# A hybrid retention and sparse attention step: the sample's index sums ahead of the last prompt tile's second selection

## The chip, the cores and the metric

The kernel runs on one core of one Trainium2 chip. A core has TensorE (PE; its weight loads are listed apart as PEld), VectorE (DVE), ScalarE (ACT), GpSimd (POOL) and SyncE (SP), which run side by side, each through its own instructions in program order, and wait for each other on semaphores. The metric is device time in microseconds, the median of several runs.

## The reference, cut to what matters

One layer takes 1024 prompt rows and 64 sample rows (with a cache of 1024 keys). After a normalisation and one input projection there are two branches: retention (rq, rk, rv and a gate rg) and sparse attention (aq, ak, av and a gate ag), in which an indexer (iq, ik and eight weights iw) picks 256 keys for each query:

```python
logits = relu(einsum('bqhd,bld->bqhl', qi, ki))
index = einsum('bqhl,bqh->bql', logits, wi)
index = where(admissible, index, -inf)
top_val, sel = top_k(index, topk)          # topk = 256
s = einsum('bqkgd,bqnkd->bqkgn', qg, kg) * hd ** -0.5   # over the gathered keys
o = einsum('bqkgn,bqnkd->bqkgd', softmax(s), vg)
```

Attention has 8 heads on 2 key heads, the indexer 8 heads. Both branches are gated, mixed by an output projection and normalised.

## The kernel before, in words

The rows are cut into nine tiles of up to 128: prompt tiles 0 to 7 and tile 8, `SAMPLE`, which holds the 64 sample rows twice, so that one row set of 128 carries two heads at a time and four passes do for eight heads. Tile t has 128(t + 1) keys, the sample 1088. There are three phases: "A" (index, selection and attention, up to about 450 us), "R" (retention) and "O" (gates and output projection).

**Phase A.** Each engine has a loop over t in its own block: the index of tile t, then `attend(t - 1)`, then the attention queries of tile t are turned (`turn_aq`). So the attention of a tile runs one step behind its index. `index_order(t)` and `attention_order(t)` write out the order of the steps, and each engine goes through the same lists and does its part of each step.

**Index.** For every head and every chunk of keys (for the sample four passes of three chunks: 384, 384 and 320) PE multiplies turned queries with turned keys into a bank of PSUM (lines 958 and 959), ACT applies relu in place (line 1314), and DVE adds the bank, weighted, to `idx` (lines 1542 and 1545), which drains the bank. `idx` is one buffer for all tiles. For the sample two halves of rows still have to be added: PE multiplies `idx` with a fold matrix (line 950), ACT copies the result back into `idx` (line 1320).

**Selection.** ACT sums `idx` and its squares (lines 1325 and 1327, with `work` as the unused output), POOL makes a first threshold of them in eleven small steps (`guess_threshold`, lines 1986 to 1996), and DVE counts the keys above it in `work` and moves it, five times (`search`, line 1564), between the scores of the attention of the tile before. `keep` and two `complete` steps (lines 1597 and 1599: the eight largest, then taken out) finish it, and `choose` writes the mask `bias` (line 1621). The second `complete` and `choose` are the end of DVE's `attend`. Should the threshold be far off, `choose` copies `idx` to `work` and sorts from there.

**Attention.** Per head: PE makes the scores in one bank per chunk (lines 1014 and 1015), DVE adds `bias` and takes the minimum (line 1709), ACT takes the exponential (line 1261), PE turns the result (line 1020), ACT copies it (line 1272), PE multiplies with the values (line 1031). The scores of two heads are made ahead of the first exponential. Before a head's scores can be used for t, `bias` of t and the turned queries `aqT` must be there: ACT makes their high halves (line 1175), DVE the low ones (`lo_queries`, line 1499), which drains their bank.

**Projections.** A projection is 24 matmuls of 512 columns (`PRODUCTS`, line 870). In prompt tiles the projection `aq` of the attention queries is spread between the matmuls of the index. For the sample it stands in `attend(7)`: in `attention_order(7)` after the scores of heads 0 and 1 and the first two exponentials. ACT copies it out at the same place (line 1218), POOL rotates it. After the loop, PE's block has three steps in this order: `turn_queries("turn_aq", 8, aq_row)`, `project_r("q", 0, True)`, which is the first projection of phase R, and `attend(8)`.

**Banks.** PSUM has eight banks. `take` hands them out when the program is written: a key without a fixed bank gets `turn[0] % among`, and `turn[0]` grows by one. `among` is 7 in phase A (5 for the steps within `attend(8)`); bank 7 is for the attended values and for `aq` of the prompt tiles. Before PE fills a bank it waits until the drains of all its earlier uses are counted (`wait_free`). Phase R has fixed banks: `R_BANK = {"q": 5, "k": 6, "v": 2, "kv": 3, "out": 4, "turn_q": 0, "turn_k": 1, "scores": 7}`.

**Weights.** Weights stand in four slots, each with a high and a low half of 8 rows k (`w_hi`, `w_lo`). `items` is the order in which they are loaded over three stages by SP, rounded by ACT (line 1170) and split by DVE (line 1455). Slot 0 holds `iq` and then `rk`, slot 2 `aq` and then `rv`. `late_at` puts 7 of the 16 items of `rk` and `rv` into `attend(7)` and 9 into `attend(8)`.

Of the kernel before, what the change touches and what calls it, by code (L numbers as in the profile page):

```python
# [173 lines left out]
def index_order(t):  # L174


    order, steps = [], [("index", h, c) for h in range(heads_of(t)) for c in range(len(chunks_of(t)))]
    before = done = AHEAD.get(t, 0)
    spread = -(-len(steps) * 3 // 4)
    for i, step in enumerate(steps):  # L180
        order.append(step)
        if i < spread and t != SAMPLE and before < PRODUCTS:
            upto = before + (PRODUCTS - before) * (i + 1) // spread
            order.append(("aq", done, upto))
            done = upto
# [19 lines left out]
def searched(t):  # L205

    return keys_of(t) > TOPK
# [59 lines left out]
def hybrid_stream_step(nc, x_prompt, x_sample, state_ret, cache_k, cache_v, cache_kidx, norm_g, w_in,  # L267
# [20 lines left out]
    with ExitStack() as ctx:  # L288
# [10 lines left out]
        SLOTS = 4  # L299
        where_slots, w_bytes = place[0], KD * BW * 4  # L300
# [46 lines left out]
        idx = sb("idx", [P, NK])  # L347
        work = sb("work", [P, NK + 8])
# [11 lines left out]
        ao = probs[0][:, 0:BW]  # L360

# [112 lines left out]
        def take_attention(t):  # L474

            among = NB - 3 if t == SAMPLE else NB - 1
            for step in attention_order(t):
                if step[:2] == ("between", "turn"):
                    take_turned(step[2])
                elif step[0] == "between" and step[1] in ("ci", "ck"):  # L480
                    for key in cached_banks(*step[1:]):
                        take(key, among=among)
                elif step[0] == "between" and step[1] not in ("weights", "rk", "angles"):
                    take((step[1], "A", step[2]))
                elif step[0] in ("score", "turn"):
                    take((*step, t), among=among)
            take(("attended", t), NB - 1)
# [12 lines left out]
        for t in range(TILES):  # L500
            if t != SAMPLE:
                take(("aq", "A", t), NB - 1)
            for kind, *step in index_order(t):
                if kind == "index":
                    take(("index", *step, t))
                elif kind == "x":
                    take_x(step[0])
                elif kind == "fold":
                    take(("fold", step[1]))
            if t:  # L510
                take_attention(t - 1)
            else:
                take_rows(1)
            take(("turn_aq", "A", t))
# [134 lines left out]
        def slot_items(slot, what):  # L649
# [4 lines left out]
                 + slot_items(0, "rk") + slot_items(2, "rv") + slot_items(1, "rg")  # L654
# [34 lines left out]
        late = [(w, k) for w in ("rk", "rv") for k in range(KD)]  # L689
# [10 lines left out]
        def _(sp):  # L700
# [108 lines left out]
            for i in range(item_no["rk", 0], item_no["rk", STAGES]):  # L809
                load(i)  # L810
            load_turned("R", 0)
            load_cached_keys(0)
            for k in range(STAGES, KD):
                load(item_no["rk", k])
            load_cached_keys(1)
            for i in range(item_no["rv", 0], item_no["rg", STAGES]):
                load(i)
# [24 lines left out]
        def _(pe):  # L842
# [88 lines left out]
            def index(t):  # L931
# [7 lines left out]
                for kind, h, c in index_order(t):  # L939
# [5 lines left out]
                    if kind == "fold":  # L945
# [4 lines left out]
                        pe.matmul(of(("fold", c))[:, 0:b - a], fold_t[:], idx[:, a:b], start=True, stop=True)\  # L950
# [29 lines left out]
            def between(name, t):  # L980
# [7 lines left out]
                elif name == "aq":  # L988
                    project("aq", "aq", "A", t, False)
# [170 lines left out]
        def _(act):  # L1160
# [140 lines left out]
            for t in range(TILES):  # L1301
# [13 lines left out]
                if searched(t):  # L1315
                    n = keys_of(t)
                    if t == SAMPLE:
                        for c, (a, b) in enumerate(chunks_of(t)):
                            wait_filled(act, ("fold", c))
                            act.copy(idx[:, a:b], of(("fold", c))[:, 0:b - a]).then_inc(*drains(("fold", c)))  # L1320
# [4 lines left out]
                    act.activation(work[:, 0:n], idx[:, 0:n], ACT.Identity, accum_out=total).then_inc(index_summed, 1)  # L1325
                    act.wait_ge(index_summed, 2 * no + 1)
                    act.activation(work[:, 0:n], idx[:, 0:n], ACT.Square, accum_out=squares)\
# [121 lines left out]
        def _(dve):  # L1449
# [80 lines left out]
            def add_index(t):  # L1530

                dve.wait_ge(kv_roped, t + 1)
                for kind, h, c in index_order(t):
# [7 lines left out]
                    if h == 0:  # L1541
                        ins = dve.tensor_scalar(idx[:, a:b], of(key)[:, 0:b - a], iw_s[:, 0:1], None, ALU.mult)
                    else:
                        wait_drained(dve, ("index", h - 1, c, t))
                        ins = dve.scalar_tensor_tensor(out=idx[:, a:b], in0=of(key)[:, 0:b - a],  # L1545
                                                       scalar=iw_s[:, h:h + 1], in1=idx[:, a:b],
# [8 lines left out]
            def search(t, i):  # L1555
# [8 lines left out]
                step(dve.tensor_scalar(work[:, 0:n], idx[:, 0:n], above, None, ALU.is_gt, ALU.add, accum_out=seen))  # L1564
# [18 lines left out]
            def keep(t):  # L1583
# [4 lines left out]
                step(dve.scalar_tensor_tensor(out=work[:, 0:n], in0=work[:, 0:n], scalar=TAKEN, in1=idx[:, 0:n],  # L1588
# [12 lines left out]
            def choose(t):  # L1601
# [9 lines left out]
                with dve.If(off > 0):  # L1611
                    dve.sem_clear(whole_step)
                    dve.tensor_copy(work[:, 0:n], idx[:, 0:n]).then_inc(whole_step, 1)
# [76 lines left out]
            def attend(t):  # L1690
# [58 lines left out]
            for t in range(TILES):  # L1749
                add_index(t)  # L1750
                if t:
# [408 lines left out]
```

## Time and profile before

| | us |
|---|---|
| median of 3 runs | 864.31 (864.25 to 864.48) |
| the profiled execution | 860.57 |
| its span | 859.0 |
| PE busy | 775.1 (90%) |
| DVE busy | 481.3 (56%) |
| ACT busy | 337.2 (39%) |
| POOL busy | 170.2 (20%) |
| mean granted TensorE clock | 0.971 |

The profile is that of one execution. Busy time is the sum of an engine's instructions; a matmul's end is modelled, so a busy PE is not PE at its peak. The granted clock is 1.00 at 2.4 GHz and 0.50 at 1.2 GHz. All times in the rows are microseconds from the span's start.

### The profile page before, as it was taken

The page shows a single profiled execution, that of the slowest core. Times are in us where ns is not written, and L with a number is a line of the kernel's source. Part 1 is how long each engine was busy: PE and PEld are TensorE (multiplying, and loading weights), DVE is VectorE, ACT ScalarE, POOL GpSimd, SP SyncE. Part 2 cuts the span into 40 slices and gives each one's busy share as a digit, 9 for nine tenths or more (in the row PEclk, how much of TensorE's full clock was granted, in tenths as well). Part 3 has the DMA queues.
Part 4 walks back from the last instruction along what each step waited for, and adds up shares of the span by engine and source line. Part 5 has one row for each costly group of instructions (what it writes and reads, how often), then busy time and mean ns, then how long its engine had stood idle before and what let it go on. Part 6 is the DMA issues. An engine that isn't in the chain of part 4 may idle for free.

```text
span 859.0 us, 12294 instructions
## 1 busy us (share of the span) xinstructions
PE 775.1 (90%) x4165; PEld 652.7 (76%) x4165; DVE 481.3 (56%) x1189; ACT 337.2 (39%) x755; POOL 170.2 (20%) x364
## 2 busy tenths in 40 slices
PE   4899998899989999798897999999999999999993
PEld 3788877777877878677785888888777788888872
DVE  6543687878788897869753433333256533232334
ACT  5655555757566575566462111111235211001110
POOL 1332314040312113010103222222231111011111
PEclk9998989999999999989999899999999999999997
DMA  9521020212103011021534312121456533333331
GB/s 280 178 95 39 24 100 27 87 33 75 38 21 135 8 56 35 26 70 50 157 123 128 93 68 67 67 67 67 153 166 210 173 98 102 116 103 122 122 98 37
DMA packets 35903, 79.80 MB, mean 93 GB/s; under 512 B 12688, under 2 KB 13856, under 8 KB 34576
## 3 DMA queue, kind: packets, MB, share of 16 engines
q1 hardware_dynamic: 28880, 59.55, 22.0%
q0 software_dynamic: 6544, 19.57, 7.1%
q8 instruction: 25, 0.41, 0.2%
q14 instruction: 22, 0.18, 0.1%
q10 hardware_dynamic: 432, 0.09, 0.1%
HBM read 58.67 MB, written 20.53 MB: 92 GB/s over the span
## 4 chain that ended last, share of the span: by engine, by line
PE 57%; DVE 19%; DMA 7%; issue 7%; ACT 6%; POOL 2%; SPq 0%; DVEq 0%; POOLq 0%; ACTq 0%
PE bank L870 38%; PE bank L1031 3%; DVE probs L1709 3%; DVE w_lo L1455 3%; PE bank L889 2%; PE bank L1020 2%; DVE work L1564 2%; DMA xT<-turned_x 2%; PE bank L902 2%; DMA stage<-in_w_out 2%; ACT pT L1272 1%; DMA turned_x<-xT 1%; PE bank L958 1%; PE bank L959 1%; DVE idx L1545 1%
## 5 line engine op out<-in xcount | busy, mean ns | idle before, releaser
L870 PE MATMUL bank<-w_hi,xT 128*128 128x512 f32 (+1 forms) x1072 | 346.2, 391 | 8.7 <-DVE xT L1491 5.4
L870 PEld LDWEIGHTS bank<-w_hi,xT 128*128 128x128 f32 x1072 | 201.3, 190 | 53.3 <-DMA xT<-turned_x 5.2
L870 PE MATMUL bank<-w_lo,xT 128*128 128x512 f32 (+1 forms) x536 | 207.1, 386 | 0.0
L870 PEld LDWEIGHTS bank<-w_lo,xT 128*128 128x128 f32 x536 | 102.2, 191 | 17.0
L1031 PE MATMUL bank<-v_sb,pT 128*128 128x64 f32 x648 | 90.6, 279 | 7.7 <-ACT pT L1272 7.3
L1031 PEld LDWEIGHTS bank<-v_sb,pT 128*128 128x128 f32 x648 | 84.1, 198 | 14.1 <-ACT pT L1272 13.2
L870 PE MATMUL bank<-w_hi,mT 128*128 128x512 f32 x256 | 82.2, 396 | 2.4 <-issue 2.0
L1272 ACT COPY pT<-bank 128x512 f32<-128x512 f32 (+3 forms) x104 | 49.6, 490 | 66.0 <-PE bank L1020 65.2
L1020 PE MATMUL bank<-ident,probs 128*128 128x128 f32 x324 | 55.6, 284 | 16.7 <-ACT probs L1261 16.6
L1261 ACT ACTIVATE probs<-probs,low 128x128 f32<-128x128 f32 (+8 forms) x68 | 54.5, 802 | 40.9 <-DVE low L1709 40.7
L870 PEld LDWEIGHTS bank<-w_hi,mT 128*128 128x128 f32 x256 | 48.2, 188 | 14.7 <-issue 2.4
L1020 PEld LDWEIGHTS bank<-ident,probs 128*128 128x128 f32 x324 | 39.7, 148 | 25.6 <-ACT probs L1261 23.3
L1314 ACT ACTIVATE bank<-bank 128x384 f32<-128x384 f32 (+5 forms) x108 | 48.7, 479 | 25.1 <-PE bank L959 24.6
L1545 DVE SCALAR_TENSOR_TENSOR idx<-bank,iw_s,idx 128x384 f32<-128x384 f32 (+5 forms) x93 | 52.0, 610 | 5.7 <-ACT bank L1314 3.7
L1175 ACT CAST mT<-bank 128x512 fp32r<-128x512 f32 (+1 forms) x18 | 9.3, 566 | 114.1 <-PE bank L902 104.6
L1373 ACT ACTIVATE ro<-bank 128x128 f32<-128x128 f32 x36 | 9.5, 278 | 104.8 <-PE bank L1097 104.8
L870 PE MATMUL bank<-w_lo,mT 128*128 128x512 f32 x128 | 50.5, 395 | 0.0
L1709 DVE CUSTOM_DVE_ANT_0 probs<-bank,bias 128x384 f32<-128x384 f32 (+5 forms) x68 | 36.4, 540 | 22.2 <-PE bank L1015 21.1
L958 PE MATMUL bank<-kiT_hi,w_lo 128*128 128x384 f32 (+5 forms) x108 | 39.2, 366 | 8.9 <-DVE w_hi L1499 4.4
L1014 PE MATMUL bank<-kT_hi,w_hi 128*128 128x384 f32 (+5 forms) x108 | 41.0, 382 | 1.2 <-DVE w_hi L1499 1.1
L1665 DVE TENSOR_TENSOR rq_row<-bank,rot_r 128x512 f32<-128x512 f32 x9 | 6.2, 691 | 60.2 <-PE bank L870 45.6
L1455 DVE SCALAR_TENSOR_TENSOR w_lo<-stage,g_in,w_hi 128x512 fp32r<-128x512 f32 x40 | 29.0, 764 | 16.4 <-ACT w_hi L1170 16.1
(208 smaller groups left out, 1211.0 us busy)
## 6 DMA issues: line engine op xcount, KB each, us to landing
xT<-turned_x SPq DMA_DIRECT2D x34, 512.0 KB, 4.5
stage<-in_w_in SPq DMA_DIRECT2D x40, 256.0 KB, 3.1
turned_x<-xT SPq DMA_DIRECT2D x9, 1024.0 KB, 5.3
xin<-in_x_prompt SPq DMA_DIRECT2D x16, 256.0 KB, 3.9
y_row<-in_x_prompt SPq DMA_DIRECT2D x16, 256.0 KB, 5.1
stage<-in_w_out SPq DMA_DIRECT2D x16, 256.0 KB, 3.0
out<-y_row POOLq DMA_DIRECT2D x16, 256.0 KB, 2.4
early<-in_w_in SPq DMA_DIRECT2D x3, 1024.0 KB, 7.5
```

The source lines that it names most:

```text
L870: mm = pe.matmul(out, (lo if which == 2 else hi)[:, k, :], (w_lo if which == 1 else w_hi)[slot][:, k, 0:width], start=(i == 0), stop=(i == ...
L889: mm = pe.matmul(of(key)[:], both, w[slot][:, k, :], start=(k == 0 and which == 0), stop=(k == KD - 1 and which == 1))
L958: pe.matmul(out, iqT[:, h, :], kiT_hi[:, a:b], start=True, stop=False)
L1014: pe.matmul(out, aqT[:, h, :], kT_hi[:, kv, a:b], start=True, stop=False)
L1020: mm = pe.transpose(of(key)[0:rows, j * P:(j + 1) * P], probs_of(t, h)[:, blk * P:blk * P + rows], ident[:])
L1031: mm = pe.matmul(of(("attended", t))[:, h * HD:(h + 1) * HD], pT[group_no[t, h, n] % 2][0:rows, j, :], v_sb[0:rows, blk, kv * HD:(kv + 1) ...
L1261: act.activation(probs_of(t, h)[:, 0:keys_of(t)], probs_of(t, h)[:, 0:keys_of(t)], ACT.Exp, bias=low[:, h, g:g + 1], scale=-1.0, accum_out ...
L1272: ins = act.copy(pT[n % 2][:, 0:len(full), :], of(key)[:, 0:len(full) * P].rearrange("p (j n) -> p j n", n=P))
L1314: act.activation(of(key)[:, 0:b - a], of(key)[:, 0:b - a], ACT.Relu).then_inc(relued, 1)
L1455: dve.scalar_tensor_tensor(out=w_lo[SLOT[w]][:, k, 0:WIDTH[w]], in0=raw(i)[:, 0:WIDTH[w]], scalar=g[:, k:k + 1], in1=w_hi[SLOT[w]][:, k, 0 ...
L1545: ins = dve.scalar_tensor_tensor(out=idx[:, a:b], in0=of(key)[:, 0:b - a], scalar=iw_s[:, h:h + 1], in1=idx[:, a:b], op0=ALU.mult, op1=ALU ...
L1709: dve.tensor_tensor_reduce(out=probs_of(t, h)[:, a:b], in0=of(key)[:, 0:b - a], in1=bias[:, a:b], scale=-float(HD) ** -0.5, scalar=low[:, ...
```

## The change

The sample's index sums go to a buffer of their own, `idx_s`, which lies over rows 5 to 7 of the low half of weight slot 0; `unused`, the place for ACT's unused output, lies over the same rows of its high half. DVE's second `complete` and `choose` for tile 7 move out of `attend(6)`: they now come behind `add_index(8)`. PE's projection `aq` of the sample moves out of `attend(7)` to between the index matmuls and the folds of the sample, and its output goes to bank 7 instead of one of the seven in rotation. ACT's copy of it stays where it was. In the order of loads, rows 5 to 7 of `rk` change places with rows 0 and 1 of `rv`.

```diff
     if t == SAMPLE:
+        order.append(("aq", 0, PRODUCTS))
         order += [("fold", 0, c) for c in range(len(chunks_of(t)))]
...
+        LATE_ROW = 5
...
+        idx_s, unused = (sb(n, [P, NK], at=[where_slots + s * w_bytes + LATE_ROW * BW * 4])
+                         for n, s in (("idx_s", SLOTS), ("unused", 0)))
...
+        def idx_of(t):
+
+            return idx_s if t == SAMPLE else idx
...
-                elif step[0] == "between" and step[1] not in ("weights", "rk", "angles"):
+                elif step[0] == "between" and step[1] not in ("weights", "rk", "angles", "aq"):
                     take((step[1], "A", step[2]))
...
         for t in range(TILES):
-            if t != SAMPLE:
-                take(("aq", "A", t), NB - 1)
+            take(("aq", "A", t), NB - 1)
...
-                 + slot_items(0, "rk") + slot_items(2, "rv") + slot_items(1, "rg")
+                 + slot_items(0, "rk")[:LATE_ROW] + slot_items(2, "rv")[:2]
+                 + slot_items(0, "rk")[LATE_ROW:] + slot_items(2, "rv")[2:] + slot_items(1, "rg")
...
-        late = [(w, k) for w in ("rk", "rv") for k in range(KD)]
+        first_late = item_no["rk", 0]
+        late = [item[1:] for item in items[first_late:first_late + 2 * KD]]
...
-                        pe.matmul(of(("fold", c))[:, 0:b - a], fold_t[:], idx[:, a:b], start=True, stop=True)\
+                        pe.matmul(of(("fold", c))[:, 0:b - a], fold_t[:], idx_s[:, a:b], start=True, stop=True)\
...
-                elif name == "aq":
-                    project("aq", "aq", "A", t, False)
...
-                            act.copy(idx[:, a:b], of(("fold", c))[:, 0:b - a]).then_inc(*drains(("fold", c)))
+                            act.copy(idx_s[:, a:b], of(("fold", c))[:, 0:b - a]).then_inc(*drains(("fold", c)))
...
-                    act.activation(work[:, 0:n], idx[:, 0:n], ACT.Identity, accum_out=total).then_inc(index_summed, 1)
+                    out = unused if t == SAMPLE else work
+                    act.activation(out[:, 0:n], idx_of(t)[:, 0:n], ACT.Identity, accum_out=total)\
+                       .then_inc(index_summed, 1)
...
-                if t != SAMPLE and searched(t + 1):
-                    complete(t + 1, 8)
-                if t != SAMPLE:
-                    wait_drained(dve, last_score(t, heads - 1))
-                    choose(t + 1)
+                if t not in (NT - 2, SAMPLE):
+                    finish_choice(t + 1)
+
+            def finish_choice(t):
+
+                if searched(t):
+                    complete(t, 8)
+                wait_drained(dve, last_score(t - 1, heads_of(t - 1) - 1))
+                choose(t)
...
             for t in range(TILES):
                 add_index(t)
+                if t == SAMPLE:
+                    finish_choice(NT - 1)
                 if t:
                     attend(t - 1)
```

In DVE's `add_index`, `search`, `keep` and `choose`, and in ACT's sum of squares, `idx` becomes `idx_of(t)`. SP's loads of these weights follow the new order, by item numbers instead of by names.

## Rows read from the trace of the kernel before

**Rows 1.** The page, chain that ended last, by engine.

```profile
PE 57%; DVE 19%; DMA 7%; issue 7%; ACT 6%; POOL 2%; SPq 0%; DVEq 0%; POOLq 0%; ACTq 0%
```

**Rows 2.** Timeline of DVE, 357 to 384: start, us, engine, line, operation, [idle before <-releaser].

```profile
357.86 0.22 DVE L1596 TENSOR_SCALAR drop<-cst,found 128x8 f32<-128x8 f32 x1
...
362.56 1.39 DVE L1499 TENSOR_TENSOR w_hi<-bank,w_hi 64x512 fp32r<-64x512 f32 x2
...
363.98 1.60 DVE L1542 TENSOR_SCALAR idx<-bank,iw_s 128x384 f32<-128x384 f32 x3
...
365.50 4.61 DVE L1545 SCALAR_TENSOR_TENSOR idx<-bank,iw_s,idx 128x384 f32<-128x384 f32 x9
...
373.39 0.69 DVE L1709 CUSTOM_DVE_ANT_0 probs<-bank,bias 128x512 f32<-128x512 f32 x1 [3.29 <-PE bank L1015]
...
379.41 1.34 DVE L1564 TENSOR_SCALAR_CACHE_REDUCE work<-idx,found 128x1088 f32<-128x1088 f32 x1 [2.87 <-POOL found L1996]
...
383.10 0.69 DVE L1709 CUSTOM_DVE_ANT_0 probs<-bank,bias 128x512 f32<-128x512 f32 x1 [1.18 <-PE bank L1015]
```

**Rows 3.** Timeline of PE, 364 to 373.

```profile
364.00 0.69 PE L958 MATMUL bank<-kiT_hi,w_lo 128*128 128x384 f32 x1 [4.43 <-DVE w_hi L1499]
...
369.18 3.57 PE L950 MATMUL bank<-idx,fold_t 128*128 128x384 f32 x6 [1.17 <-DVE idx L1545]
```

**Rows 4.** Timeline of ACT, 357 to 381.

```profile
357.62 1.19 ACT L1175 CAST w_hi<-bank 64x512 fp32r<-64x512 f32 x2 [1.42 <-PE bank L902]
...
370.86 0.48 ACT L1320 COPY idx<-bank 128x384 f32<-128x384 f32 x1 [2.39 <-PE bank L950]
...
372.19 0.48 ACT L1320 COPY idx<-bank 128x384 f32<-128x384 f32 x1 [0.85 <-PE bank L950]
...
372.84 0.43 ACT L1320 COPY idx<-bank 128x320 f32<-128x320 f32 x1 [0.17 <-PE bank L950]
...
375.65 1.14 ACT L1261 ACTIVATE probs<-probs,low 128x1024 f32<-128x1024 f32 x1
...
380.71 1.08 ACT L1272 COPY pT<-bank 128x512 f32<-128x512 f32 x2
```

**Rows 5.** Windows: stretch, length, busy by engine (instructions), PEclk, DMA share, GB/s.

```profile
361.00:362.00 1.00, 0.00 (x0) 0.00 (x0) 0.17 (x1) 0.12 (x1) 0.00 (x0) 0.98 0.00 0
...
372.00:373.00 1.00, 1.00 (x5) 0.79 (x4) 0.00 (x0) 0.64 (x2) 0.00 (x0) 0.90 0.00 0
...
381.00:421.00 40.00, 34.59 (x249) 30.46 (x249) 35.03 (x85) 22.18 (x39) 5.80 (x11) 1.00 0.45 124
...
421.00:450.00 29.00, 27.82 (x180) 24.12 (x179) 16.64 (x42) 18.09 (x33) 0.12 (x1) 1.00 0.36 114
...
478.00:479.00 1.00, 1.00 (x6) 0.82 (x5) 0.23 (x1) 0.00 (x0) 0.74 (x1) 0.99 0.44 131
```

**Rows 6.** Timeline of PE, 413 to 473.

```profile
413.05 0.61 PE L902 MATMUL bank<-ident,aq_row 128*128 128x128 f32 x4
...
413.42 0.48 PE L870 MATMUL bank<-w_hi,xT 128*128 128x512 f32 x1
...
420.34 0.44 PE L1014 MATMUL bank<-kT_hi,w_hi 128*128 128x384 f32 x1 [1.09 <-DVE w_hi L1499]
...
439.23 0.48 PE L870 MATMUL bank<-w_hi,xT 128*128 128x512 f32 x1
...
462.52 1.16 PE L1080 MATMUL bank<-rv_row,kd_row 128*128 128x128 f32 x8 [2.19 <-POOL kd_row L2046]
...
472.21 0.76 PE L1096 MATMUL bank<-state,rqdT 128*128 128x128 f32 x2 [2.94 <-DVE rsT L1768]
```

**Rows 7.** Timeline of DVE, 419 to 436.

```profile
419.43 0.86 DVE L1499 TENSOR_TENSOR w_hi<-bank,w_hi 64x256 fp32r<-64x256 f32 x2
...
434.86 1.41 DVE L1455 SCALAR_TENSOR_TENSOR w_lo<-stage,g_in,w_hi 128x512 fp32r<-128x512 f32 x2
```

**Rows 8.** Timeline of POOL, around 450.

```profile
450.54 2.46 POOL L2006 DMA_DIRECT2D attended<-probs  x4 [29.42 <-DVE probs L1726]
```

More of the change, by code:

```diff
@@ L808, in _ @@
             store_turned(SAMPLE)
-            for i in range(item_no["rk", 0], item_no["rk", STAGES]):
+            for i in range(first_late, first_late + STAGES):
                 load(i)
@@ L812, in _ @@
             load_cached_keys(0)
-            for k in range(STAGES, KD):
-                load(item_no["rk", k])
+            for i in range(first_late + STAGES, first_late + KD):
+                load(i)
             load_cached_keys(1)
-            for i in range(item_no["rv", 0], item_no["rg", STAGES]):
+            for i in range(first_late + KD, item_no["rg", STAGES]):
                 load(i)
@@ L1324, in _ @@
                     no = len([x for x in range(t) if searched(x)])
-                    act.activation(work[:, 0:n], idx[:, 0:n], ACT.Identity, accum_out=total).then_inc(index_summed, 1)
+                    out = unused if t == SAMPLE else work
+                    act.activation(out[:, 0:n], idx_of(t)[:, 0:n], ACT.Identity, accum_out=total)\
+                       .then_inc(index_summed, 1)
                     act.wait_ge(index_summed, 2 * no + 1)
-                    act.activation(work[:, 0:n], idx[:, 0:n], ACT.Square, accum_out=squares)\
+                    act.activation(out[:, 0:n], idx_of(t)[:, 0:n], ACT.Square, accum_out=squares)\
                        .then_inc(index_summed, 1)
@@ L1541, in add_index @@
                     if h == 0:
-                        ins = dve.tensor_scalar(idx[:, a:b], of(key)[:, 0:b - a], iw_s[:, 0:1], None, ALU.mult)
+                        ins = dve.tensor_scalar(idx_of(t)[:, a:b], of(key)[:, 0:b - a], iw_s[:, 0:1], None, ALU.mult)
                     else:
                         wait_drained(dve, ("index", h - 1, c, t))
-                        ins = dve.scalar_tensor_tensor(out=idx[:, a:b], in0=of(key)[:, 0:b - a],
-                                                       scalar=iw_s[:, h:h + 1], in1=idx[:, a:b],
+                        ins = dve.scalar_tensor_tensor(out=idx_of(t)[:, a:b], in0=of(key)[:, 0:b - a],
+                                                       scalar=iw_s[:, h:h + 1], in1=idx_of(t)[:, a:b],
                                                        op0=ALU.mult, op1=ALU.add)
@@ L1563, in search @@
                 now, was = counted(t, i)
-                step(dve.tensor_scalar(work[:, 0:n], idx[:, 0:n], above, None, ALU.is_gt, ALU.add, accum_out=seen))
+                step(dve.tensor_scalar(work[:, 0:n], idx_of(t)[:, 0:n], above, None, ALU.is_gt, ALU.add, accum_out=seen))
                 step(dve.tensor_scalar(now, seen, -AIM, None, ALU.add))
@@ L1587, in keep @@
                 step(dve.memset(work[:, n:n + 8], TAKEN))
-                step(dve.scalar_tensor_tensor(out=work[:, 0:n], in0=work[:, 0:n], scalar=TAKEN, in1=idx[:, 0:n],
+                step(dve.scalar_tensor_tensor(out=work[:, 0:n], in0=work[:, 0:n], scalar=TAKEN, in1=idx_of(t)[:, 0:n],
                                               op0=ALU.mult, op1=ALU.add))
@@ L1612, in choose @@
                     dve.sem_clear(whole_step)
-                    dve.tensor_copy(work[:, 0:n], idx[:, 0:n]).then_inc(whole_step, 1)
+                    dve.tensor_copy(work[:, 0:n], idx_of(t)[:, 0:n]).then_inc(whole_step, 1)
                     dve.wait_ge(whole_step, 1)
```

## The prediction, made before the changed kernel ran

> **What bounds the kernel now.** I read the chain that ended last, then the timelines of each engine around the sample's index, then the windows with the granted clock. PE makes 57% of the chain and DVE 19% [rows 1]. After about 475 us the work is phases R and O, which the change does not touch; what it does there is to start them earlier or later. So the question is when the sample's attention ends and POOL can store it, 450.54 now [rows 8]; everything after moves with it, one for one, as far as I can see.
>
> Before that there are three places that matter.
>
> First, 357 to 373. DVE begins the second selection of tile 7 at 357.86 and comes to the low halves of the turned queries at 362.56: 4.7 us [rows 2]. PE has by then issued six of the twelve index chunks, in six of the seven rotating banks; the seventh is the one of `turn_aq` 7, which those low halves drain, and PE stands for 4.43 us [rows 3]. Its clock falls during that pause (0.98 in 361 to 362, and half after it) and is back only at 372.1 (0.90 in 372 to 373) [rows 5]. DVE sums the index from 363.98 to 370.1, then the folds, ACT's sums and POOL's guess follow.
>
> Second, 373 to 383. The first scores of tile 7 reach DVE at 373.39, ACT's first exponential starts at 375.65 only because its index sums stand ahead of it, DVE's first count waits until 379.41 for POOL, and its third head's scores until 383.10 for PE, which has made the 24 matmuls of `aq` meanwhile [rows 2, 4].
>
> Third, 383 to 421: DVE is the limit (35.03 us busy of 40 between 381 and 421, with PE at 34.59 in it at full clock) [rows 5]. What is won at 383.10 should therefore arrive undiminished at the end of `choose(8)`, where DVE makes the low query halves, 419.43 plus 0.86 = 420.29 [rows 7]. While DVE chooses, PE turns the sample's queries at 413.05 and fills its time with the first projection of phase R, from 413.42; the scores follow at 420.34 after 1.09 us of idleness, so it ended at 419.25 [rows 6].
>
> **The index sums ahead of the selection.** DVE's low halves need ACT's high ones, which start at 357.62 with 0.6 us each [rows 4]. So they run from about 358.3 to 359.7 instead of ending at 363.95. PE's pause shrinks from 4.43 us to some tenths, and the clock should stay up. DVE's twelve sums take 1.52 + 4.61 = 6.13 us [rows 2]: 359.7 to 365.8. PE's last chunk needs the bank of the fifth drained (five of twelve sums, 2.6 us in): PE ends the index at about 362.65.
>
> **The `aq` projection moved.** 24 matmuls took 413.42 to 419.25, less 0.25 of tail: 5.6 us [rows 6]. From 362.65 they end at 368.25. The sums are done at 365.8, so the folds wait 2.4 us for PE: this is a new cost, and I count it in. ACT's copies of the folds began at 370.86, 372.19 and 372.84, so a fold takes 1.33 us at half clock and 0.65 at full [rows 4]; three at full clock from 368.25, with 0.3 of latency, put the last copy at 370.5, against 372.84: 2.3 us earlier. The sums and POOL's guess hang on this copy, so ACT's exponentials start at 373.3 and DVE's first count at 377.1, ending at 379.6 (2.5 us of steps). The second selection, 4.7 us from 365.8, ends at 370.5, and PE's first scores are there at 371.1; hence it costs nothing, but with only 0.6 us to spare.
>
> Removing `aq` from behind the scores takes the cover away from PE there: it then stands idle from 372.5 to 374.6 for the exponential, and again for ACT's copies, which come at 376.1 instead of 380.71 [rows 4]. The third head's scores are then ready for DVE at 378.5, before DVE wants them at 379.6. DVE gets them 3.5 us before 383.10. Bounds: 2.3 (only what the folds win, if PE's 1.18 us stay) and 4.6 (all that ACT's copies win). I take 3.5, since DVE's own queue sets it. The low query halves of the sample then end at 416.8.
>
> **The bank of the turned queries.** This is the part that decides. `aq` 8 no longer takes a place in the rotation, so every key after it moves by one. I counted the takes: `turn_aq` 7 is take 319 (bank 4, from 319 mod 7), which agrees with PE's 4.43 us at the seventh chunk [rows 3]. From there to `turn_aq` 8 come 12 index chunks, 3 folds, 16 scores, 16 turned groups, 2 banks of cached keys and `aq`: now take 370, bank 6. Without `aq` it is take 369, bank 5. And bank 5 is the fixed bank of phase R's q projection, which PE issues straight after turning the queries. Today it starts at 413.42 with no wait. Changed, `wait_free` holds it until DVE has made the low halves from that same bank, and `attend(8)` is queued behind it on PE: scores, turned cached keys, all heads; ACT and DVE wait for those in turn.
>
> So PE turns the queries at 409.5, stands until 416.8, and makes the projection in the open. At full clock that is 5.6 us. But the pause is 6.9 us; in one of 4.43 the clock fell [rows 3, 5], and after the pause of 2.94 us before 472.21 it was back only at 478.0, 5.8 us later (0.99 in 478 to 479) [rows 5, 6]. After 364.00 it took 8.1 us. I take 5.8 us at half clock, in which 2.9 us of work is done, so 2.9 us are lost, less some where weight loads overlap: 2.7. Ends: 0 and, with the whole projection at half clock, 5.6. The projection ends at 416.8 + 5.6 + 2.7 = 425.1, and the scores start there instead of at 420.34: 4.8 us later.
>
> Two rules of the Trainium skill bear on this. In "PSUM — Partial Sum Buffer", PSUM bank collisions, PSUM is to be guarded bank by bank with semaphores, and another bank is to be used while one is read. By it the wait cannot simply be dropped; the kernel's own count is such a guard, and rows 3 show one of its waits, so the trace agrees. The same page (Engine vs sequencer instructions) says matmuls start in program order, so the scores would not overtake the projection; no row here shows this for a held projection. With scores overtaking, the sum would be that of the second rival.
>
> **The other edits.** The bank numbers of the rest move alike, and the steps in between keep their distance in the rotation or lose one place of seven; each earlier user there is at least five fills old. `idx_s` over rows 5 to 7 of slot 0 costs nothing, as the iq projection of the sample is over by then. `rk` 5 to 7 are split in `attend(8)`'s heads 0 and 1, the last at 434.86 plus 1.41, and PE wants them at 439.23 [rows 6, 7]: 3 us of cover; without it up to one split, 0.75 us. SP's reload of xT comes earlier, once `aq` is made, and delays no load that has less than several us to spare. All else on POOL and SP keeps its order.
>
> **Sum.** -3.5 + 5.6 + 2.7 = +4.8 us on the way to 450.54. Against the profiled execution's 860.57 that is 865.4; on the median, 864.31, which lies 3.7 us above it, 869.1.
>
> **Rivals.**
> 1. The wait on bank 5 does not arise or is over at once (my count is off by one, or the bank's drains are reached earlier). Then only the first part is left, faster: 864.31 - 3.5 = 860.8. For it: the trace hides bank numbers. Against it: the count fits the wait at 364.00. It decides at whether the first matmul of the q projection has a wait for L1499 before it.
> 2. The projection is held, but the delay is partly swallowed in `attend(8)`, since heads wait there for exponentials anyway, or the gain is above 3.5: 864.31 - 3.5 + 4.15 = 865.0 if half of the 8.3 us is swallowed. Against it: between 421 and 450 PE is busy for 27.82 of 29 us [rows 5], so it can make up 1.2 us at most.
> 3. The clock stays at full through PE's pause: 866.4. The pause of 2.19 us before 462.52 left it up, but 6.9 us is longer than any pause that did.
> 4. The gain is lost too: PE's new idle of 2.1 us at 372.5 brings the clock down, or the folds come late, so that DVE starts its third head hardly earlier: 864.31 + 8.3 = 872.6. Against it: again the 2.19 us that left the clock alone [rows 6]; and at half clock PE would still have the third head ready near 379.9.
>
> **Chances.** The forecast 0.68 (its own range 867.5 to 871.5), rival 1 0.13, rival 2 0.08, rival 3 0.05, rival 4 0.06. Under 0.2% (1.7 us) this kernel's times can hardly be told apart. Slower: forecast, 3 and 4, 0.79. Within: most of rival 2, 0.07. Faster: rival 1 and the rest, 0.14. The range takes rival 3 and half of rival 2 in, and the upper side up to the projection wholly at half clock with a smaller gain: 864.6 to 872.2.
>
> **What would show it.** Right: no 4.43 us pause of PE near 360 and a clock of 1.00 there; `choose(7)` behind the sums, near 370; DVE's third head at about 379.6; PE idle for some 7 us near 410 to 417 ahead of L870, released by DVE L1499, with a clock of 0.50 after it; scores of the sample near 425; POOL's store near 455.3. Wrong: a q projection straight after the turned queries, or scores of the sample before 422.

## The result, and the profile after

| | before | after |
|---|---|---|
| median of 20 runs each, us | 862.17 (856.13 to 864.75) | 866.61 (861.54 to 871.29) |
| the profiled execution, us | 860.57 | 862.77 |
| its span, us | 859.0 | 861.2 |
| mean granted clock | 0.971 | 0.973 |

The ratio of after to before is 1.0053, with a 95% interval of 1.0032 to 1.0073: the changed kernel is 4.6 us slower (2.8 to 6.3). Forecast were 4.8 us on 864.31, which gives 869.1. The change came out as forecast; the absolute time, 866.61, lies 2.5 us under it, because the kernel before has a median of 862.17 over 20 runs and not the 864.31 of its first three. (Here and below a gain or loss in us is the ratio's distance from 1 times the median of before beside it; the difference of the two medians can stand a microsecond or so off it.) The two profiled executions are only 2.2 us apart; where the rest is, stands below.

The two executions don't reach attention 6 at the same time: DVE's last product of it (line 1726, after 1735) starts at 357.25 before and at 355.90 after. So I count from that event, written R, in every kernel. In the kernel before it is this line:

```profile
357.25 0.69 DVE L1726 TENSOR_TENSOR probs<-bank,rden 128x512 f32<-128x512 f32 x1 [0.70 <-PE bank L1031]
```

DVE after, in the same form as [rows 2] and [rows 7]: the last product of attention 6, the index sums (first three), the second selection, the first score of tile 7, the first count, the third head's first score, the low halves of the sample's queries, the sample's first score.

```profile
355.90 0.69 DVE L1735 TENSOR_TENSOR probs<-bank,rden 128x512 f32<-128x512 f32 x1 [0.70 <-PE bank L1038]
...
358.30 1.60 DVE L1551 TENSOR_SCALAR idx_s<-bank,iw_s 128x384 f32<-128x384 f32 x3
...
364.47 0.23 DVE L1605 TENSOR_SCALAR drop<-cst,found 128x8 f32<-128x8 f32 x1
...
369.61 0.69 DVE L1718 CUSTOM_DVE_ANT_0 probs<-bank,bias 128x512 f32<-128x512 f32 x1 [0.84 <-PE bank L1022]
...
375.63 1.35 DVE L1573 TENSOR_SCALAR_CACHE_REDUCE work<-idx_s,found 128x1088 f32<-128x1088 f32 x1 [2.88 <-POOL found L2011]
...
378.29 0.69 DVE L1718 CUSTOM_DVE_ANT_0 probs<-bank,bias 128x512 f32<-128x512 f32 x1 [0.42 <-PE bank L1022]
...
414.58 0.86 DVE L1508 TENSOR_TENSOR w_hi<-bank,w_hi 64x256 fp32r<-64x256 f32 x2
...
424.54 0.56 DVE L1718 CUSTOM_DVE_ANT_0 probs<-bank,bias 128x384 f32<-128x384 f32 x1 [9.10 <-PE bank L1022]
```

The sums stand ahead of the selection and go to `idx_s`. The third head's score comes at R + 22.39 (378.29 - 355.90); in [rows 2] it is R + 25.85 (383.10 - 357.25): 3.46 us won. The low halves come at R + 58.68, against 62.18 in [rows 7]: still 3.50 us won. The sample's first score comes at R + 68.64, against 63.85 (421.10, from 420.34 in [rows 6] and DVE's delay): 4.8 us lost. All that was lost lies in DVE's 9.10 us of idleness between the last two lines.

PE after, as in [rows 3] and [rows 6]: first matmul of `aq`, the folds, the turns of head 0, the sample's queries turned, the first and the last matmul of the q projection, the sample's scores.

```profile
361.40 0.39 PE L879 MATMUL bank<-w_hi,xT 128*128 128x512 f32 x1
...
366.98 1.99 PE L959 MATMUL bank<-idx_s,fold_t 128*128 128x384 f32 x6
...
373.14 1.52 PE L1027 MATMUL bank<-ident,probs 128*128 128x128 f32 x8 [2.31 <-ACT probs L1268]
...
408.25 0.61 PE L911 MATMUL bank<-ident,aq_row 128*128 128x128 f32 x4
...
415.49 0.80 PE L879 MATMUL bank<-w_hi,xT 128*128 128x512 f32 x1 [6.64 <-DVE w_hi L1508]
...
423.65 0.39 PE L879 MATMUL bank<-w_hi,xT 128*128 128x512 f32 x1
...
423.88 0.34 PE L1021 MATMUL bank<-kT_hi,w_hi 128*128 128x384 f32 x1
```

The pause of 4.43 us is gone, `aq` and the folds follow the index without a gap. Then the reader sees the line that decides: 6.64 us of idleness before L879, released by DVE w_hi L1508, which are the low halves. Before, this projection ran from 413.42 with no wait [rows 6]. From 415.49 to 423.88 it takes 8.39 us.

The granted clock after (stretch, length, busy by engine, PEclk third from the end), as in [rows 5]:

```profile
361.00:362.00 1.00, 1.00 (x6) 0.91 (x6) 1.00 (x3) 1.00 (x3) 0.00 (x0) 1.00 0.03 8
...
373.00:374.00 1.00, 0.85 (x6) 0.86 (x7) 0.00 (x0) 1.00 (x2) 0.83 (x3) 0.82 1.09 188
...
411.00:412.00 1.00, 0.00 (x0) 0.00 (x0) 0.93 (x4) 0.00 (x0) 0.99 (x2) 0.60 1.14 312
...
415.00:416.00 1.00, 0.51 (x1) 0.50 (x2) 0.43 (x1) 0.00 (x0) 0.27 (x1) 0.50 0.97 332
...
421.00:422.00 1.00, 1.00 (x4) 0.79 (x4) 0.00 (x0) 0.00 (x0) 0.00 (x0) 0.78 0.00 0
...
422.00:423.00 1.00, 1.00 (x6) 0.79 (x5) 0.00 (x0) 0.00 (x0) 0.00 (x0) 1.00 0.00 0
```

It is full at 361, where it was about to fall before. It falls half a microsecond behind PE's pause of 2.31 us (PE resumes at 373.14, the clock falls at 373.6: 0.82 in 373 to 374), and again within the pause of 6.64 us (0.60 in 411 to 412). It is back at 421.4, 5.9 us after PE resumed.

POOL after, as in [rows 8]: the stores of the sample's rows, and its next work.

```profile
454.28 2.46 POOL L2021 DMA_DIRECT2D attended<-probs  x4 [38.01 <-DVE probs L1735]
...
464.18 1.03 POOL L2061 TENSOR_TENSOR kd_row<-rk_row,cst 128x512 f32<-128x512 f32 x1 [7.44 <-issue]
```

And in the kernel before, the same next work of POOL, and DVE's first work behind the attention, which waits for angles that POOL loads after kd_row:

```profile
461.44 1.03 POOL L2046 TENSOR_TENSOR kd_row<-rk_row,cst 128x512 f32<-128x512 f32 x1 [8.45 <-issue]
...
469.20 0.69 DVE L1665 TENSOR_TENSOR rq_row<-bank,rot_r 128x512 f32<-128x512 f32 x1 [14.50 <-issue]
```

The stores start at R + 98.38, against 93.29: 5.1 us later. But POOL's idleness behind them is 7.44 us here and was 8.45 us in the kernel before, and the retention hangs on it (PE's product at 462.52 [rows 6] waits for kd_row); that takes 1.0 of the 5.1 us back in this one pair of executions. The earlier R takes another 1.35. What is left, 2.7, is 0.5 us from the 2.2 of the spans, which I don't follow further. In the single profiles of the other kernels below in which kd_row follows the stores, this idleness is 7.95 to 9.73 us, so it says nothing about the change. This, and the clock's stretches at half speed, which lie differently in each execution, make single executions of one kernel differ by microseconds (861.54 to 871.29 for the changed kernel); the medians decide.

### The profile page after: what moved, and what is told of

Same layout as the page of the kernel before. It is cut to its first block, busy times and chain, and to the rows that moved or that the text cites. A ratio compares the mean times of both kernels' runs of the same rounds, so it can differ in the third digit from the quotient of the medians.

```text
span 861.2 us, 12317 instructions
## 1 busy us (share of the span) xinstructions
PE 774.5 (90%) x4165; PEld 650.5 (76%) x4165; DVE 481.4 (56%) x1189; ACT 335.4 (39%) x755; POOL 170.1 (20%) x364
## 4 chain that ended last, share of the span: by engine, by line
PE 57%; DVE 19%; ACT 7%; issue 7%; DMA 6%; POOL 2%; SPq 0%; DVEq 0%; ACTq 0%; POOLq 0%
PE bank L879 40%; PE bank L1038 3%; DVE probs L1718 3%; DVE w_lo L1464 3%; PE bank L898 2%; DVE work L1573 2%; PE bank L1027 2%; DMA xT<-turned_x 2%; PE bank L911 2%; DMA stage<-in_w_out 2%; ACT pT L1279 1%; DMA turned_x<-xT 1%; ACT w_hi L1177 1%; PE bank L967 1%; ACT probs L1268 1%
## 5 line engine op out<-in xcount | busy, mean ns | idle before, releaser
L879 PE MATMUL bank<-w_hi,xT 128*128 128x512 f32 (+1 forms) x1072 | 349.5, 395 | 15.3 <-DVE w_hi L1508 6.6
L879 PEld LDWEIGHTS bank<-w_hi,xT 128*128 128x128 f32 x1072 | 203.2, 192 | 61.5 <-DVE w_hi L1508 6.9
L879 PE MATMUL bank<-w_lo,xT 128*128 128x512 f32 (+1 forms) x536 | 209.0, 390 | 0.0
L879 PEld LDWEIGHTS bank<-w_lo,xT 128*128 128x128 f32 x536 | 103.2, 192 | 17.5
L879 PE MATMUL bank<-w_hi,mT 128*128 128x512 f32 x256 | 82.1, 396 | 2.8 <-issue 2.5
L879 PEld LDWEIGHTS bank<-w_hi,mT 128*128 128x128 f32 x256 | 48.2, 188 | 14.8 <-issue 2.9
L879 PE MATMUL bank<-w_lo,mT 128*128 128x512 f32 x128 | 50.5, 395 | 0.0
L1554 DVE SCALAR_TENSOR_TENSOR idx<-bank,iw_s,idx 128x384 f32<-128x384 f32 (+5 forms) x84 | 47.3, 610 | 5.2 <-ACT bank L1321 3.1
```

The source lines that it names most:

```text
L879: mm = pe.matmul(out, (lo if which == 2 else hi)[:, k, :], (w_lo if which == 1 else w_hi)[slot][:, k, 0:width], start=(i == 0), stop=(i == ...
L1554: ins = dve.scalar_tensor_tensor(out=idx_of(t)[:, a:b], in0=of(key)[:, 0:b - a], scalar=iw_s[:, h:h + 1], in1=idx_of(t)[:, a:b], op0=ALU.m ...
```

## The experiments

### The bank, apart again

```diff
+            if t == SAMPLE:
+                turn[0] += 1
             take(("turn_aq", "A", t))
```

> The changed kernel with one edit: the rotation skips one place before the sample's turned queries, so that they come to bank 6 again and no longer share bank 5 with phase R's q projection. Theory A (the shared bank holds the projection, which costs 5.6 us in the open and some 2.7 us of clock): PE starts the projection right behind the turned queries, the gain of 3.5 us ahead of it stays, and the kernel is 3.5 us faster than before (ratio about 0.996), some 8 us faster than the changed one. Theory B (the loss comes from the moved aq projection, which holds the folds and leaves PE without cover behind the scores): nothing changes, 4 us slower than before.

Measured: 857.64 us against 861.13, ratio 0.9958 (0.9930 to 0.9986), 3.6 us faster than before. PE around the q projection:

```profile
410.05 0.48 PE L881 MATMUL bank<-w_hi,xT 128*128 128x512 f32 x1
...
416.94 0.44 PE L1023 MATMUL bank<-kT_hi,w_hi 128*128 128x384 f32 x1 [1.07 <-DVE w_hi L1510]
```

The projection starts right behind the turned queries, and the scores wait 1.07 us for the low halves, as in [rows 6]. The third head comes at R + 22.40, as in the changed kernel, the sample's first score at R + 60.38. The edit moves the turned queries by one bank; the banks of `attend(8)` behind them in the rotation move along. So theory B falls: with `aq` moved and the banks apart the kernel wins. The shared bank costs the changed kernel 0.95% (1.0053 less 0.9958), 8.2 us, and in the two traces the sample's first score lies 8.26 us apart (R + 68.64 and R + 60.38). Forecast were 5.6 + 2.7 = 8.3. (Whether `aq` had to move is another question; a kernel below puts it.)

### The shared bank put into the kernel before

```diff
-            take(("turn_aq", "A", t))
+            take(("turn_aq", "A", t), 5 if t == SAMPLE else None)
```

> The kernel before with one edit: the sample's turned queries are put in bank 5, nothing else. Theory A: PE stands from about 413.6 to 420.3, then 24 matmuls in 8.3 us, scores of the sample 8.3 us later than now: ratio 1.0096, 870.5 us against 862.2. Theory B: the sharing costs under 1 us, ratio 1.000 to 1.001.

Measured: 868.64 us against 861.13, ratio 1.0071 (1.0038 to 1.0104). PE around the q projection:

```profile
413.95 0.60 PE L902 MATMUL bank<-ident,aq_row 128*128 128x128 f32 x4
...
420.59 0.79 PE L870 MATMUL bank<-w_hi,xT 128*128 128x512 f32 x1 [6.04 <-DVE w_hi L1499]
...
428.01 0.34 PE L1014 MATMUL bank<-kT_hi,w_hi 128*128 128x384 f32 x1
```

6.04 us of pause, then 7.4 us of projection (420.59 to 428.01), with nothing else of the change in the kernel but that `attend(8)` starts its rotation one bank earlier. The sample's first score is at R + 71.82 against 63.85, 8.0 us later; the timed difference, 6.1 us, lies somewhat below, and its interval (3.3 to 9.0) holds both. The clock was back earlier here than in the changed kernel (after 3.9 us instead of 5.9), which makes the projection 1.0 us shorter; on the other side the first head of tile 7 came 0.7 us later in this execution. The forecast, 8.3 us and 1.0096, lies inside the interval too, near its upper end.

### The pause filled

```diff
+            def keep_warm(n):
+                key = ("k", "R", 0)
+                wait_free(pe, key)
+                for i in range(n):
+                    w = w_hi[SLOT["rq"]][:, i % KD, :]
+                    pe.matmul(of(key)[:], w[:, 0:P], w, start=True, stop=True)
...
+            keep_warm(24)
             project_r("q", 0, True)
```

> The changed kernel with 24 matmuls of 512 columns (their result is not used) on PE between the turned queries and the q projection, into a bank that is free, 5.6 us at full clock in a pause of 6.6. Theory A: the clock stays at 1.00, the projection takes 5.6 us instead of 8.3, and the kernel is 2 us slower than before (ratio 1.0024) and 2.7 us faster than the changed one. If the clock is no part of the loss: as the changed one, 4.5 us slower than before (1.005). If the fillers run into the end of the pause, up to 0.5 us are lost again.

Measured: 863.21 us against 861.13, ratio 1.0020 (0.9997 to 1.0043). PE: the queries turned, the first matmul of the projection, behind the fillers, and its last.

```profile
410.66 0.60 PE L911 MATMUL bank<-ident,aq_row 128*128 128x128 f32 x4
...
417.94 0.51 PE L879 MATMUL bank<-w_hi,xT 128*128 128x512 f32 x1 [1.19 <-DVE w_hi L1517]
...
423.39 0.40 PE L879 MATMUL bank<-w_hi,xT 128*128 128x512 f32 x1
```

The projection takes 417.94 to 423.62, 5.7 us, where it took 8.4: the clock was 2.7 us of the loss in these two traces, as forecast (the medians say 2.8, with intervals that overlap). The sample's first score is at R + 65.97, 2.7 us ahead of the changed kernel. What remains against the kernel before is 5.6 us of projection less 3.5 us of gain.

### The `aq` projection left where it was

```diff
-        order.append(("aq", 0, PRODUCTS))
...
+                elif name == "aq":
+                    project("aq", "aq", "A", t, False)
```

The bank is again taken from the rotation, so that the turned queries stand in bank 6.

> The changed kernel with the aq projection left in the attention of tile 7, in the rotation, as before; the index sums in their own buffer ahead of the second selection stay. The turned queries are then in bank 6. By my steps the folds start at 365.8 instead of 368.25 and POOL's guess is up to 2.4 us earlier than in the changed kernel; DVE's third head starts near 378.3, 4.8 us before the kernel before: ratio 0.9944 to 0.996. The rival (the aq projection has to move for the gain to come, since PE would pause before the folds, fall to half clock and make aq slowly): 0 to 2 us faster than before, 0.998 to 1.000.

Measured: 855.97 us against 861.13, ratio 0.9926 (0.9900 to 0.9953): 6.4 us faster than before. PE's folds, and DVE's first count and third head:

```profile
365.74 3.68 PE L959 MATMUL bank<-idx_s,fold_t 128*128 128x384 f32 x6 [1.93 <-DVE idx_s L1556]
...
376.08 1.35 DVE L1575 TENSOR_SCALAR_CACHE_REDUCE work<-idx_s,found 128x1088 f32<-128x1088 f32 x1 [1.89 <-POOL found L2013]
...
379.79 0.69 DVE L1720 CUSTOM_DVE_ANT_0 probs<-bank,bias 128x512 f32<-128x512 f32 x1 [1.19 <-PE bank L1024]
```

The folds start at R + 7.61, where they started at R + 11.08 in the changed kernel behind `aq`. The third head comes at R + 21.66 (22.39 changed), and PE is what it waits for now (1.19 us). In this execution the clock fell in the 1.93 us before the folds (they take 3.68 us, against 1.99 in the changed kernel). So the move of `aq` was not needed for the gain. Its cover, the pause between index and folds, is too small to pay for the wait of the folds. I had forecast the third head 4.8 us earlier than before and a ratio of 0.9944 to 0.996; this trace has it 4.2 us earlier, while the timing says 6.4 us (4.0 to 8.6). The profiled execution is the longest of the nine, and one in which the clock fell; two kernels below, where it stayed, have the third head near R + 20.1, 5.75 us earlier than before.

### The selection left where it was

```diff
-                if t not in (NT - 2, SAMPLE):
+                if t != SAMPLE:
...
-                if t == SAMPLE:
-                    finish_choice(NT - 1)
```

With the banks apart, this leaves only the move of `aq`.

> The changed kernel with DVE's second selection of tile 7 back in its old place ahead of the sample's index sums, and with the turned queries of the sample in bank 6; so of the change only the move of the aq projection is left. Theory A (the move by itself costs, it is the sums' place that wins): PE pauses 4.4 us and falls to half clock again, makes aq at half clock behind the index, the folds start near 375.5 instead of 369.2, DVE's third head some 3.5 us later than before: ratio 1.004. The rival (the aq projection's new place wins something by itself, since it no longer stands between scores and values): 0.997 to 1.000.

Measured: 863.28 us against 861.86, ratio 1.0019 (0.9994 to 1.0044). PE's first index chunk behind the pause, its folds, and DVE's third head:

```profile
363.95 0.69 PE L969 MATMUL bank<-kiT_hi,w_lo 128*128 128x384 f32 x1 [4.43 <-DVE w_hi L1510]
...
373.82 1.99 PE L961 MATMUL bank<-idx_s,fold_t 128*128 128x384 f32 x6
...
384.80 0.69 DVE L1720 CUSTOM_DVE_ANT_0 probs<-bank,bias 128x512 f32<-128x512 f32 x1
```

The pause of 4.43 us is there again, and the folds come at R + 16.63 instead of 11.93 [rows 3]. The third head is at R + 27.61, 1.8 us later than before, not 3.5. Direction right, size half: I had `aq` run at half clock, and in this execution the clock was back 1.0 us after the projection began (`aq` from 367.75, the clock low from 362 to 368.8), so that the folds ran at full clock too. The interval touches 1, so that the timed loss is likely but not certain.

### A third of `aq` ahead of the folds

```diff
-            order.append(("aq", 0, PRODUCTS))
+            order.append(("aq", 0, PRODUCTS // 3))
...
+                elif name == "aq":
+                    project("aq", "aq", "A", t, False, (PRODUCTS // 3, PRODUCTS))
```

> The changed kernel with the turned queries of the sample in bank 6 and only 8 of the 24 matmuls of aq ahead of the folds; 16 stand where all stood before. Theory A: 1.9 us of aq fill PE's pause before the folds, so it keeps its clock, and the rest ends at about the time that the first exponential is there; the folds no longer wait for PE. From DVE's last product of attention 6 to its third head of tile 7: 25.85 us in the kernel before, 22.4 in the changed one, 20.0 here. Ratio 0.993. If the clock falls in the pause after all, 21.5 and 0.995.

Measured: 855.62 us against 861.86, ratio 0.9920 (0.9891 to 0.9948). PE's folds, DVE's first count and third head:

```profile
366.13 2.10 PE L961 MATMUL bank<-idx_s,fold_t 128*128 128x384 f32 x6
...
374.88 1.35 DVE L1577 TENSOR_SCALAR_CACHE_REDUCE work<-idx_s,found 128x1088 f32<-128x1088 f32 x1 [0.29 <-POOL found L2015]
...
378.63 0.69 DVE L1722 CUSTOM_DVE_ANT_0 probs<-bank,bias 128x512 f32<-128x512 f32 x1 [1.19 <-PE bank L1026]
```

The folds have no wait and take 2.10 us, the third head comes at R + 20.11: forecast 20.0. Against `aq` left whole (0.9926) this is no difference that the timing can tell. The next kernel, with `aq` whole, shows why: in its execution the clock did not fall before the folds, and its third head came at R + 20.10 as well. The third only keeps PE from a pause that cost 1.6 us in the one profiled execution in which the clock fell.

### POOL's stores later

POOL is the same in the kernels before and after, but what it does behind the sample's attention came up with each profile above. So I tried it by itself.

```diff
-            store_attended(SAMPLE)
+            wait_drained(pool, ("attended", SAMPLE))
             pool.wait_ge(r_early_in, R_EARLY)
             decay_rows(0, 0)
+            load_angles(1)
+            store_attended(SAMPLE)
...
-            load_angles(1)
             retain_tile(0)
```

On the kernel with `aq` left:

> The kernel with aq left in the attention of tile 7 (turned queries in bank 6), and with POOL's first step of phase R (kd_row) and its load of the angles ahead of its four stores of the sample's attended rows. Theory C (POOL's 7 to 10 us without work between those stores and kd_row come from the stores, and DVE's 14.4 us pause behind it hangs on them): kd_row starts within 1 us of the attended values, DVE's pause shrinks by 8 us or more, and PE's two pauses of 2.2 and 2.9 us there vanish: 4 to 5 us less than with aq staying, ratio 0.988. The rival (the 7 to 10 us come from something else, an instruction fetch of that stretch of code): kd_row still starts some 8 us after POOL's last work, ratio 0.9926 as with aq staying.

On the kernel before:

> The kernel before with the same edit on POOL alone. Theory C: 4 to 5 us faster than before, ratio 0.9945. The rival: 1.000.

Measured: 851.62 us, ratio 0.9892 (0.9855 to 0.9928), and 853.33 us, ratio 0.9918 (0.9886 to 0.9950), against 861.86. On the kernel before that is 7.1 us (4.3 to 9.8), where I expected 4 to 5. On the kernel with `aq` left it is 2.9 us by the ratios (0.9926 to 0.9892, intervals overlapping), where I expected 4 to 5 as well. So the edit wins something in both, and how much is known to a few microseconds only. POOL and DVE in the first of the two:

```profile
448.43 1.80 POOL L2063 TENSOR_TENSOR kd_row<-rk_row,cst 128x512 f32<-128x512 f32 x1 [31.38 <-DVE rk_row L1685]
...
450.94 2.49 POOL L2023 DMA_DIRECT2D attended<-probs  x4
...
455.14 1.46 POOL L2087 TENSOR_TENSOR rqdT<-rqT,start_t 128x512 f32<-128x512 f32 x1
...
455.13 0.69 DVE L1676 TENSOR_TENSOR rq_row<-bank,rot_r 128x512 f32<-128x512 f32 x1 [3.69 <-PE bank L879]
```

kd_row starts as soon as DVE has rotated its input, with no idleness of POOL's own before it, and DVE has its angles at 455.13, waiting by then only for PE. PE's two pauses of [rows 6], 2.19 and 2.94 us, are gone, and with them the fall of its clock in the second (at half from 471 to 478 before). So theory C stands against its rival: the idleness belongs to the place behind the four stores.

The trace of the second one shows something else. Up to the sample's stores it is the kernel before, word for word, and yet:

```profile
368.30 2.10 PE L950 MATMUL bank<-idx,fold_t 128*128 128x384 f32 x6 [1.17 <-DVE idx L1545]
...
380.77 0.69 DVE L1709 CUSTOM_DVE_ANT_0 probs<-bank,bias 128x512 f32<-128x512 f32 x1 [1.19 <-PE bank L1015]
```

The folds run at full clock (3.57 us in [rows 3]), and the third head comes at R + 24.41 and not at R + 25.85. Nothing was changed there; the clock was back sooner.

### Only the angles ahead

```diff
+            pool.wait_ge(rk_ready, 1)
+            load_angles(1)
             store_attended(SAMPLE)
             pool.wait_ge(r_early_in, R_EARLY)
             decay_rows(0, 0)
```

> The kernel before with only POOL's load of the second angles ahead of the four stores; kd_row stays behind them. It splits the edit of e8_before_late. If the 8 us without work belong to the place behind the four stores, kd_row still starts some 10.9 us after POOL's first store, PE's kv product waits for it as before, but DVE has its angles early: the pause of DVE is gone, PE pauses once: ratio 0.995. If the 8 us were those of the load (it comes before kd_row here): kd_row starts right behind the stores and the ratio is 0.992 as in e8_before_late.

Measured: 863.08 us against 863.51, ratio 0.9989 (0.9960 to 1.0019): no gain that can be told, where I expected 4 us (0.995, just outside the interval). POOL and PE:

```profile
454.62 0.54 POOL L2039 DMA_DIRECT2D rot_r<-in_rope_ret  x1 [31.46 <-DVE rk_row L1674]
...
455.16 2.49 POOL L2006 DMA_DIRECT2D attended<-probs  x4
...
465.65 1.15 POOL L2046 TENSOR_TENSOR kd_row<-rk_row,cst 128x512 f32<-128x512 f32 x1 [8.00 <-issue]
...
466.86 2.08 PE L1080 MATMUL bank<-rv_row,kd_row 128*128 128x128 f32 x8 [4.93 <-POOL kd_row L2046]
```

kd_row still comes 10.5 us after the first store, so the 8 us are not those of the load. But the edit does one thing more than to split: its load waits for the rotated rk, and holds the stores with it. They start at R + 96.07 (93.29 before) and kd_row at R + 106.56 (104.19 before), 2.4 us later. And PE now has one pause of 4.93 us where it had two, and the product behind it takes 2.08 us instead of 1.16 in [rows 6]: the clock has fallen. Made this way, the angles alone gather two pauses (2.19 and 2.94 us) into one of about the same sum. Whether they would win something without holding the stores is not shown. What POOL does in its 8 us is open: they are there whenever kd_row comes right behind the four stores, and in the kernel above `rqdT`, which follows the same stores and three loads, shows none. I did not try other orders.

### Both together

> Both finds together: the index sums in their own buffer ahead of the second selection, 8 of aq's 24 matmuls ahead of the folds, the turned queries in bank 6, and POOL's four stores of the sample's rows behind kd_row and the load of the angles. If the parts add up (0.992 and 0.9918, less nothing): ratio 0.984, 848 us against 862. If aq's third gave nothing over aq staying: as e7_store_late, 0.989.

Measured: 850.56 us against 863.51, ratio 0.9846 (0.9806 to 0.9887), 13.3 us faster than before; forecast 0.984 (interval 0.9806 to 0.9887). Here the parts add up, though with `aq` left and the stores later they fell short of it (0.9892, where the two ratios multiply to 0.9845). This version beats both kernels.

## Why the prediction was right

**The gain at the index, 3.5 us: right, and by its steps.** The low halves of tile 7 were to end 2.5 us after R and ended at R + 2.4 (358.30, where the sums start). Index sums to R + 8.57, forecast 8.55. `aq` from R + 5.50 to 11.1, forecast 5.4 to 11.0. Folds in 1.99 us at full clock, as forecast from two copies at either clock [rows 4]. First count at R + 19.73, forecast 19.85. Third head at R + 22.39, forecast 22.35. That it then arrives undiminished (3.50 at the low halves) fits DVE as the limit from there on [rows 5]. That the sizes meet to within 0.1 us is partly luck: in four executions that share the program of before up to here, the third head comes at R + 25.85, 26.52, 24.41 and 26.06, so that another one would have made the gain anything from 2.0 to 4.1 us. The firmer ground is the timed 3.6 us (1.2 to 6.0) of the kernel with the banks apart.

**The shared bank, 5.6 + 2.7 us: right.** The count of the takes was the step with the most weight, because the trace shows no bank numbers. The first kernel above takes the wait away by one step of the rotation, the second puts it and the loss into the kernel before, the third separates the clock's share: 2.7 us. The projection took 8.39 us (forecast 8.3), PE's pause was 6.64 (6.9), and the clock was at half for 5.9 us of the projection (5.8).

**The absolute time: the base was off.** 866.61 lies inside the stated range, but under the 867.5 to 871.5 that the prediction gave the forecast itself, and at rival 3's 866.4. It is not rival 3: the clock did fall in the pause (0.50 from 412 on), and filling the pause gave the 2.7 us back. The three runs that stood for the kernel before lay 2.1 us above its median of 20.

**The rule that matmuls keep program order.** The Trainium skill, "PSUM — Partial Sum Buffer", Engine vs sequencer instructions, states it, and no row of before showed it for a held projection. The trace of after agrees as far as it goes: DVE's low halves, which the scores need, are done at 415.44, and the scores start at 423.88, behind the whole projection. That a held projection keeps back matmuls that are ready is not shown, since the scores wait for the same low halves as the projection.

**Rival 4's first half came true and cost almost nothing.** PE's new pause behind the scores was 2.31 us, not 2.1, and the clock fell right behind it (0.82 in 373 to 374, and the turns of head 0 took 1.52 us instead of 1.04). As the rival's own sum had it, the third head was delayed hardly at all: DVE waited 0.42 us for PE, and came at R + 22.39 all the same. The argument against the rival, that a pause of 2.19 us leaves the clock alone, was a single observation: in the kernel with the selection left in its place the pause at the same point is 2.21 us, and there the clock falls right behind it (PE resumes at 464.33, 0.69 in 464 to 465).

**What the prediction missed.** It took the waiting of the folds for a cost inside a gain, which is true, but did not ask whether `aq` had to move at all. With `aq` left, the folds start 3.5 us earlier, and by the medians 2.8 us more are won (0.9926 against 0.9958, intervals overlapping). Nor did it look into the 14.5 us of DVE's idleness behind the attention; it held them for fixed, and an edit there that has nothing to do with the change won 7.1 us on the kernel before. And the profiled execution of after was to come out near 865.4; it came out at 862.77, since R and POOL's idleness differ between executions, which I had taken as constant.

## What to carry to other kernels

Where banks are handed out in rotation and a later phase has fixed ones, taking one user out of the rotation renumbers everything behind it: count the banks at the seam, or give those users fixed banks. A long operation that is issued ahead to cover a wait must not wait for the same event; ask of each such filler what its first wait is. And when a gain is found by moving a producer, try the producer alone before moving its neighbour too: here the neighbour took, by the medians, 2.8 of 6.4 us back.

## What the runs showed of the hardware that I had not expected

How long the clock stays down after one and the same pause differs much from execution to execution. PE's pause of 4.43 us before the seventh index chunk stands, in the same program, in four profiled executions. From PE's first matmul behind it to full clock it took 8.2 us in the kernel before (364.00 to 372.2), 9.6 us in that with bank 5 (363.61 to 373.2), 8.6 us in that with the angles ahead (365.85 to 374.4) and 4.1 us in that with the stores later (363.13 to 367.2). The third head of tile 7 then came between R + 24.41 and R + 26.52.

With shorter pauses it is open whether the clock falls at all. Behind the same pause of 1.93 us before the folds it fell in one execution (folds in 3.68 us) and not in another (2.10 us). So a pause of about 2 us has a price only in some executions, and one profile of a kernel with such pauses can stand microseconds off another.
